# Eight neighbour rows as a third block of the first sample tile's attention

## What was changed

The neighbour tile has eight rows in place of 128: four from each end of the 128. Its `u`, `q` and gates are computed from a copy of those columns (`hN`); `v` and the chunk mixing still use all 128 rows. It has no attention of its own: its queries (`qN`) are a third block (a = 2) of each head in S0's attention, so that S0 has 8 x 3 x 18 = 432 steps, 144 of them with eight query rows. Behind S0's attention the merge of the neighbour tile runs, then S0's. S0's rows are loaded into `z` ahead of time and made into `hT` in the neighbour tile's projections. The first four pieces of keys and values are issued in P1's merge. Keys and values are passed over four times instead of five.

```diff
+NBR = 8
+    xb += [z[:, i * 2048:(i + 1) * 2048].bitcast(F32) for i in range(NT)]
+    hN = cvs[:, :].bitcast(BF16).rearrange("p (k t) -> p k t", k=8)
+    uN = ones_bf[:, 0:4 * NBR].rearrange("p (g t) -> p g t", g=4)
+    qN = badF[:, 0:4 * NBR].bitcast(BF16).rearrange("p (h t) -> p h t", h=NH)
+    bN = vg[:, 0, 0:NH * NBR].rearrange("p (h t) -> p h t", h=NH)
...
-    mix.append(dict(kind="nb", T=128, nt=1, ci=1, src=xs[2048:2176, :], roff=2048, nsub=1, Tq=128, nst=18))
+    mix.append(dict(kind="nb", T=NBR, nt=1, ci=1, src=xs[2048:2176, :], roff=2048, nsub=0, Tq=NBR, nst=18))
...
-        mix.append(dict(kind="s", ..., nsub=2, Tq=256, nst=18))
+        mix.append(dict(kind="s", ..., nsub=2 if i else 3, Tq=256, nst=18))
...
         def projections(t, late):                      # TensorE
-            h = hT[:, :, 0:Tn]
+            h = hN[:, :, :] if t is NBT else hT[:, :, 0:Tn]
...
+            if t is NBT:
+                for s in range(NT):
+                    trans()
...
             def scores(i):
                 h, a, k = steps[i]
+                Tq = NBR if a == 2 else t["Tq"]
...
-                                     rhs=qT[r, h, a * Tq:(a + 1) * Tq], start=True, stop=True)
+                                     rhs=qN[r, h, :] if a == 2 else qT[r, h, a * Tq:(a + 1) * Tq], start=True, stop=True)
...
-                            j = e.matmul(out=PB[4 + s][:, mm * 129:(mm + 1) * 129], lhsT=pT[(a0 + i) % 4][:, mm, kt * Tq + s * 128:kt * Tq + s * 128 + 128], rhs=V,
+                            j = e.matmul(out=PB[4 + s][0:R, mm * 129:(mm + 1) * 129], lhsT=pT[(a0 + i) % 4][:, mm, kt * Tq + s * 128:kt * Tq + s * 128 + R], rhs=V,
...
         for m, t in enumerate(mix):                    # every engine's program
             projections(t, mix[m - 1] if m and not t["fill"] else None)
+            if t is NBT:
+                continue
             attention(t)
+            if t is S0:
+                merge(NBT, None)
             merge(t, mix[m + 1] if m + 1 < len(mix) else None)
...
         def merge(t, nxt):                             # SyncE
...
+            if nxt is NBT:
+                tables(S0["roff"], T, [("av", S0["a0"])])
...
+                for s in range(NT):
+                    e.dma_start(out=xb[NSLOT + s], in_=S0["src"][s * 128:(s + 1) * 128, :]).then_inc(sem["xz"], 16)
+                for p in range(4):
+                    piece(n("pc"))
             if nxt:
                 weights(ticks["pre", nxt["m"]])
```

More of the change, by code:

```diff
@@ L218, in build_program @@
     for m, t in enumerate(mix):
-        t["late"] = mix[m - 1] if t["fill"] else None
-        t["parts"] = t["late"]["nt"] + 4 + 1 + (NFC + 2) * 4 + 9 * 5 if t["fill"] else 0
+        t["late"] = mix[m - 1] if t["fill"] and t is not S0 else None
+        t["parts"] = (t["late"]["nt"] if t["late"] else 0) + 4 + 1 + (NFC + 2) * 4 + 9 * 5 if t["fill"] else 0
     def due(t, i):
@@ L241, in build_program @@
     for m, t in enumerate(mix):
-        if t["fill"]:
+        if t["fill"] and t is not S0:
             for s in range(NT):
                 add_x("y", t["fill"]["f"], s)
-        if m + 1 < len(mix):
+        if t is NBT:
+            for s in range(NT):
+                add_x("y", 0, s)
+        elif m + 1 < len(mix):
             for s in range(mix[m + 1]["nt"]):
@@ L441, in filler @@
         def filler(t):
-            for s in range(t["late"]["nt"]):
+            for s in range(t["late"]["nt"] if t["late"] else 0):
                 trans(fbank)
@@ L452, in finish @@
         def finish(t, q):
-            ns = t["ns"]
+            ns, F, R = t["ns"][q], t["F"][q], t["rows"][q]
             k = n("bt")
-            F = ns * q + t["F0"]
             fbank(("bt", k), "bT", k + 1)
@@ L495, in values @@
                 h, a, k = steps[i]
+                q = i // nst
+                ns, R = t["ns"][q], t["rows"][q]
+                Tq = ns * R
                 if k == 0:
-                    F = ns * (i // nst) + t["F0"]
+                    F = t["F"][q]
                     for s in range(ns):
@@ L547, in merge @@
                     wdone(i, "p_" + name, w.at(name))
-                    if g == 0 and name == "ga":
-                        finish(t, NH * t["nsub"] - 1)
+                    if g == 0 and name == "ga" and t is not S0:
+                        u = S0 if t is NBT else t
+                        finish(u, NH * u["nsub"] - 1)
+                if g == 1 and t is S0:
+                    trans()
                 if g == 1 and nxt:
@@ L824, in projections @@
                     vss(k0 + s - 2)
+            if t is NBT:
+                for s in range(NT):
+                    evac(hT, s, scA, 0, 1, [norm_release(3)])
             if t["kind"] == "p":
@@ L897, in copies @@
                 w.wait_ge("av", a0 + q + 1)
-                for s in range(t["ns"]):
-                    F = t["ns"] * q + s + t["F0"]
+                for s in range(t["ns"][q]):
+                    F = t["F"][q] + s
                     if F >= 4:
@@ L907, in attention @@
                         x = a0 + i
+                        Tq = NBR if t["steps"][i][1] == 2 else t["Tq"]
                         w.wait_ge("p_s", x + 1)
@@ L938, in merge @@
                         e.activation(out=buf[:, blk, 0:Tn], in_=PB[psb[name, k]][:, 0:Tn], func=AF.Tanh, scale=0.5).then_inc(sem[name], 1)
+                if g == 1 and t is S0:
+                    h2_evac(NBT, 0)
                 if g == 1 and nxt:
@@ L1148, in projections @@
             free_temps()
+            if t is NBT:
+                w.wait_ge("xTa", uend["pre", 2] // 2)
+                w.wait_ge("xTd", (uend["pre", 2] + 1) // 2)
+                e.tensor_copy(out=hN[:, :, :].rearrange("p k (b c) -> p k b c", b=2),
+                              in_=hT[:, :, 0:128].rearrange("p k (b c) -> p k b c", b=32)[:, :, 0:32:31, :]).then_inc(sem["hN"], 1)
             for _ in range(4):
@@ L1170, in projections @@
                     w.wait_ge("th_u", k + 1)
-                    e.scalar_tensor_tensor(out=uT[:, blk - 1, 0:Tn], in0=tq[:, 0:Tn], scalar=1.0, in1=src, op0=ALU.add, op1=ALU.mult).then_inc(sem["uT"], 1)
+                    e.scalar_tensor_tensor(out=(uN if t is NBT else uT)[:, blk - 1, 0:Tn], in0=tq[:, 0:Tn], scalar=1.0, in1=src, op0=ALU.add, op1=ALU.mult).then_inc(sem["uT"], 1)
             if late:
@@ L1204, in projections @@
                                       in_=PB[psb["vt", 8 * NS1 + k]].rearrange("p (h e) -> p h e", h=4)).then_inc(sem["vp"], 1)
+            if t is NBT:
+                for s in range(2):
+                    normed(("pre", 3, s))
+                for s in range(NT):
+                    evac(hT, s, scA, 0, 1, [norm_release(3)])
+                    if s + 2 < NT:
+                        normed(("pre", 3, s + 2))
             if not t["fill"]:
@@ L1221, in gated @@
             w.wait_ge("uT", w.at("u"))
-            e.scalar_tensor_tensor(out=uT[:, g, 0:Tn], in0=pb[:, 0:Tn], scalar=0.25, in1=uT[:, g, 0:Tn], op0=ALU.mult,
-                                   op1=ALU.mult).then_inc(sem["aT"], 1)
+            if t is NBT:
+                u, mixd = two(uN[:, g, :]), ends(pb[:, 0:128])
+            else:
+                u, mixd = uT[:, g, 0:Tn], pb[:, 0:Tn]
+            e.scalar_tensor_tensor(out=u, in0=mixd, scalar=0.25, in1=u, op0=ALU.mult, op1=ALU.mult).then_inc(sem["aT"], 1)
         def filler(t):
-            for s in range(t["late"]["nt"]):
+            for s in range(t["late"]["nt"] if t["late"] else 0):
                 late_norm(t["late"], s)
@@ L1333, in merge @@
                     e.tensor_tensor(out=mT[:, g * 4 + blk, 0:Tn], in0=tga[:, blk, 0:Tn], in1=tgb[:, blk, 0:Tn], op=ALU.add).then_inc(sem["mT"], 1)
+                if g == 0 and t is S0:
+                    h2_evac(NBT, 0)
+                    normed(("pre", 4, 1))
                 if g == 0 and nxt:
@@ L1638, in filler @@
             yield
-            for s in range(t["late"]["nt"]):
+            for s in range(t["late"]["nt"] if t["late"] else 0):
                 yield
-            edges(t["late"])
+            if t["late"]:
+                edges(t["late"])
             for g in range(4):
@@ L1655, in attention @@
                 if 0 <= x < N and x % nst == nst - 1:
-                    for s in range(ns):
+                    for s in range(t["ns"][x // nst]):
                         F = n("F")
@@ L1662, in attention @@
                         root(st[:, c + 3:c + 4], st[:, c + 4:c + 5], 128, EPS, "frs")
-                if left and i % (N // 2) == 3:
+                if left and i % (24 if t is S0 else N // 2) == 3:
                     more(1)
@@ L1801, in tables @@
                 w.wait_ge("rpB", 4 * (r - 1))
-            e.dma_start(out=rC[r % 2][:, 0:cols], in_=ropeC[:, off:off + cols]).then_inc(sem["rope%d" % (r % 2)], 16)
-            e.dma_start(out=rS[r % 2][:, 0:cols], in_=ropeS[:, off:off + cols]).then_inc(sem["rope%d" % (r % 2)], 16)
```

(52 more changed lines are left out.)

136 lines of the change are left out of this document (80 added, 56 removed).

## The computation

```python
def trunk_layer(x, cond, ctx_k, ctx_v, rope, p, lam_init):
    mod = silu(cond) @ p["w_ada"] + p["b_ada"]
    sh1, sc1, g1, sh2, sc2, g2 = split(mod, 6)
    h = rmsnorm(x, p["g_pre_mix"]) * (1 + sc1) + sh1
    u, va, q, k, v, ga, gb = split(h @ p["w_in"])
    a = chunk_gmlp(gelu(u), rmsnorm(gelu(va)), w_s, b_s)      # 128-position chunks
    o = diff_attention(rope(q), concat(ctx_k, rope(k)), concat(ctx_v, v), lam)
    merged = sigmoid(ga) * (a @ w_a) + sigmoid(gb) * (rmsnorm(o) @ w_b)
    x = x + g1 * rmsnorm(merged @ w_o)
    h = rmsnorm(x) * (1 + sc2) + sh2
    a, g = split(h @ p["w_up"])
    a = depthwise_conv(a, width=3)          # needs h of the row before and of the row behind
    return x + g2 * rmsnorm((gelu(a) * g) @ p["w_down"])
```

## Baseline

| | before |
|---|---|
| median of 3 runs | 3295.83 us |
| the profiled execution's own time | 3303.18 us |
| span of its slowest core (core 1) | 3301.2 us |
| TensorE matmul busy | 2806.5 us, 85% |
| ScalarE busy | 1953.6 us, 59% |
| VectorE busy | 1492.6 us, 45% |
| read from and written to device memory | 468.33 and 88.75 MB |
| neighbour tile's attention (profiled core) | 888 to 987 us |
| first sample tile's attention | 1080 to about 1457 us |

### Its profile

How to read it: one execution, slowest core, us unless ns; L and a number is a source line. 1 busy time by engine, 2 the same in 40 slices (tenths; PEclk the granted TensorE clock), 3 DMA queues, 4 the chain that set the end, 5 groups by cost and what they waited for, 6 DMA issues and landing times.

```text
span 3301.2 us, 70842 instructions; the slowest of 8 cores (3268.5 to 3301.2 us)
## 1 busy us (share of the span) xinstructions
PE 2806.5 (85%) x24388; PEld 1564.0 (47%) x24388; DVE 1492.6 (45%) x3670; ACT 1953.6 (59%) x2945; POOL 543.3 (16%) x1084
## 2 busy tenths in 40 slices
PE   2588886878486899989899979799998899998998
PEld 1244433433354555544555544555553455553443
DVE  1354426554313455226555225545324555324865
ACT  1343334442472888763888762878873688872643
POOL 2243303121101100012100012100001211001111
PEclk9799996978797999999999999899999899999999
DMA  9899797765877233255233244223235324244453
GB/s 170 216 226 192 142 202 191 218 178 144 224 203 212 106 110 123 92 169 173 81 123 123 92 156 172 101 91 126 82 117 207 115 91 139 91 138 147 163 193 116
DMA packets 134014, 491.67 MB, mean 149 GB/s; under 512 B 16064, under 2 KB 43200, under 8 KB 106944
## 3 DMA queue, kind: packets, MB, share of 16 engines
q1 hardware_dynamic: 129488, 439.43, 41.2%
q0 software_dynamic: 4176, 47.71, 10.1%
HBM read 468.33 MB, written 88.75 MB: 169 GB/s over the span
## 4 chain that ended last, share of the span: by engine, by line
PE 60%; DVE 10%; issue 8%; ACT 7%; DMA 7%; POOL 3%; SPq 3%; DVEq 0%; ACTq 0%; POOLq 0%
PE B L511 16%; PE S L490 9%; PE B L589 8%; PE S L359 6%; PE B L359 6%; PE B L661 5%; ACT pTf L911 4%; PE B L365 3%; PE S L365 3%; DMA xb<-xs 2%; DMA ring<-Wscr 2%; DVE tb L1415 1%; DMA KV<-Vscr 1%; ACT junk L750 1%; POOL st L1561 1%
## 5 line engine op out<-in xcount | busy, mean ns | idle before, releaser
L911 ACT ACTIVATE pTf<-S 128x1024 bf16<-128x1024 f32 (+1 forms) x1328 | 1223.8, 978 | 244.9 <-PE S L490 241.5
L511 PE MATMUL B<-KV,pTf 128*128 128x129 bf16 x10048 | 719.2, 225 | 5.7 <-ACT ov L902 2.8
L511 PEld LDWEIGHTS B<-KV,pTf 128*128 128x128 bf16 x10048 | 597.4, 100 | 151.9 <-issue 145.9
L490 PE MATMUL S<-qT,KV 64*128 64x256 bf16 (+1 forms) x5312 | 445.7, 274 | 137.3 <-ACT pTf L911 88.7
L589 PE MATMUL B<-h2f,ring 128*128 128x512 bf16 x1752 | 440.7, 382 | 18.6 <-DVE z L1383 18.6
L490 PEld LDWEIGHTS S<-qT,KV 64*128 64x128 bf16 x5312 | 189.0, 95 | 439.7 <-issue 408.8
L1559 POOL TENSOR_SCALAR st<-st 128x1 f32<-128x1 f32 x356 | 90.6, 254 | 1554.0 <-DVE ov L1281 1289.8
L1561 POOL TENSOR_TENSOR st<-st,mhalf 128x1 f32<-128x1 f32 x356 | 229.2, 644 | 53.8 <-POOL st L1559 1.8
L589 PEld LDWEIGHTS B<-h2f,ring 128*128 128x128 bf16 x1752 | 158.0, 98 | 151.9 <-issue 22.5
L359 PE MATMUL S<-hT,ring 128*128 128x512 bf16 (+1 forms) x1024 | 222.3, 377 | 5.6 <-ACT hT L779 3.2
L750 ACT ACTIVATE junk<-xb 128x1024 bf16<-128x1024 f32 x82 | 86.6, 1056 | 226.1 <-DMA xb<-xs 161.3
(11 more groups left out here) (193 smaller groups left out, 3387.9 us busy)
## 6 DMA issues: line engine op xcount, KB each, us to landing
ring<-Wscr SPq DMA_DIRECT2D x182, 1024.0 KB, 5.9
KV<-Vscr SPq DMA_DIRECT2D x120, 390.0 KB, 4.2
KV<-Kscr SPq DMA_DIRECT2D x120, 384.0 KB, 3.4
xb<-xs SPq DMA_DIRECT2D x66, 512.0 KB, 8.3
Wscr<-w_t POOLq DMA_DIRECT2D x27, 1024.0 KB, 15.1
X1scr<-xb SPq DMA_DIRECT2D x24, 512.0 KB, 9.7
xb<-X1scr SPq DMA_DIRECT2D x24, 512.0 KB, 6.9
Vscr<-KV SPq DMA_DIRECT2D x9, 1040.0 KB, 17.3
```

The costliest lines, as they stand in the source:

```text
L490: j = e.matmul(out=PB[2 * P + mm][:, kt * Tq:(kt + 1) * Tq], lhsT=K[r, c0 + kt * 128:c0 + kt * 128 + 128], rhs=qT[r, h, a * Tq:(a + 1) * T ...
L511: j = e.matmul(out=PB[4 + s][:, mm * 129:(mm + 1) * 129], lhsT=pT[(a0 + i) % 4][:, mm, kt * Tq + s * 128:kt * Tq + s * 128 + 128], rhs=V, ...
L911: e.activation(out=pT[x % 4][:, :, 0:2 * Tq], in_=S[x % 2][:, :].rearrange("p (m c) -> p m c", m=2)[:, :, 0:2 * Tq], func=AF.Exp, scale=0. ...
```

## On the chip

Faster: a run takes 0.5% less time than it did.

The change makes the kernel slightly faster: 3281.94 us (median of 5 runs) against 3296.0 us, ratio 0.995 with a 95% interval of 0.9928 to 0.9973. By the ratio that is 16.5 us of the 45 us that were forecast. (Some runs of every kernel here, 3386.18 us among those of this one, fall in a slower state of the chip that has nothing to do with the change; the medians count them, the ratios leave them out.) The profiled execution took 3279.26 us, its slowest core 3277.3 us.

A forecast was written before the change was run, and what follows sets the result against it. Transfers and latency, not arithmetic, were taken to bound the stretch before the sample tile's attention, TensorE that attention. Terms: -160 + 80 (eight-row steps) + 38 (neighbours' merge) - 3 (hidden transfers) = -45 us, so 3251 us, range 3212 to 3288.

The forecast's parts named there:

- The stretch before the sample tile's attention is held up by transfers and latency, and shrinks by 160 us: From the first context tiles to the sample tile's attention: transfers and latency bound it; attention starts at about 920, not 1080 us.
- The stretching of the context tile's merge by 10 us: Second context tile's merge: transfers pulled into it were expected to stretch it by about 10 us.
- TensorE idle for 10.4 of the 46 us: Before the neighbours' attention, while their queries are moved and keys fetched: TensorE said to idle 10.4 of 46 us.
- the score matmuls load 128x128 weights: Eight-row steps in the sample tile's attention: score matmuls shrink to eight columns but still load 128x128 weights.
- The merge of the neighbours costs 38 us, 3 of them given back: Neighbours' merge: about 38 us, some 3 us back because stores and loads at the attention's end hide behind it.
- 144 eight-row steps cost 0.55 us each, 80 us: Sample tile's attention, TensorE 93% busy: 144 added eight-row steps cost nearly their full 0.55 us each, 80 us.
- a round trip of 1.2 us per small step: Eight-row steps: scores-exponential-values uncovered, 1.2 us each, 173 us in all, about 3344 us; slower by over 0.2%: chance 0.07.

## Afterwards

### Why the forecast gain came out at a third

The main cause: moving the neighbours' attention into that of the first sample tile saved 166 us ahead of it, but the eight-row steps did not cost only their matmuls there. They cost 106 us where 80 were forecast, and 51 of the 106 were no work of theirs. With two changes to the order of the surrounding work (transposes issued later, feed-forward kept out of the eight-row steps) the same attention took 430.6 instead of 481.7 us and the kernel 3228.6 us, 2.1% under the kernel before. In stages, -166 + 106 + 34 + 10 = -16 us were measured where -160 + 80 + 35 = -45 us were forecast; the 10 us are from later stages that the forecast left at nothing.

- *The stretch before the sample tile's attention is held up by transfers and latency, and shrinks by 160 us.* Right: 166.0 us. From there the 99 us stage, its keys and values (20 MB less read) and the merge are gone. The stretching of the context tile's merge by 10 us did not come: TensorE's last matmul in it stood 121.6 us behind the first exponential of that tile's attention in both kernels. The forecast calls TensorE idle for 10.4 of the 46 us ahead of the neighbours' attention; these 10.4 us are its busy time, so it was idle for 35.6. It also has the score matmuls load 128x128 weights; their rows show 64 x 128. Neither is a term of the sum.
- *The merge of the neighbours costs 38 us, 3 of them given back.* Right: this stretch grew by 33.8 us. The neighbours' merge took 39.5 us on the slowest core, a stage of transfers at 284 GB/s with TensorE busy for 12.6 us; the sample tile's merge and the next projections behind it took 112.0 instead of 116.3 us, so about 4 us came back.
- *144 eight-row steps cost 0.55 us each, 80 us.* This is the step that failed. It measured 106 us, 0.74 us a step. As a count of TensorE's work it looks good, 74 us more busy time, but that is partly luck: with both reorderings the busy time grew by 55 us only. The other 19 us are, by estimate, half the 18.6 us that the lower clock was granted for longer, and 66 more stops of TensorE, each of which counts 0.16 us of the last matmul's end as busy. Missing was the idle time, 35 us more. The forecast treated a stage in which TensorE is 93% busy as one where work is simply added. But other tasks are placed there by step number, and a third of the steps had become much shorter (18 of them take 8.9 us at best, against some 23 us for 18 steps of 256 queries):
  - The transposes of a block stood six steps behind it. Six 256-query steps give VectorE and GpSimd time for the scaling; six eight-row steps do not. TensorE waited up to 2.8 us in a head, and in four to six of the eight heads the granted clock then stood at 0.50 for 3.4 or 6.8 us. Issuing the transposes eight steps later gave 22 us. The time at the lower clock fell by 16 us with it, and TensorE's busy time in those blocks by 7 us (0.88 us in each of eight); the rest is idle time. The Trainium skill, "TensorE: Matmul & The Clock Gate", section "Terms", prices time at half clock at about half of it. By that the 16 us make 8 of the 22 us, an estimate, and the 7 us of the trace agree with it.
  - The feed-forward parts were spread evenly over 432 steps instead of 288. Pairs of 256-query steps without one are then limited by ScalarE, whose two exponentials take 2.05 us against TensorE's 1.56 us. Keeping the parts in the 256-query steps gave a further 29 us once the transposes were out of the way. 18 of these are idle time. The remaining 10 us are busy time and match, by the same estimate, 60 stops of TensorE fewer.
- *What would make it slower: a round trip of 1.2 us per small step.* It did not happen: without feed-forward work between them 18 eight-row steps took 8.87 us, 0.49 us each. The round trip is close all the same. With half of the value matmuls left out, a block of 18 steps became only 0.24 us shorter, and two steps took 0.70 us, all of it scores, exponential and back; with all of them two steps took 0.74 to 0.79 us of TensorE's own work.
- Behind these stages another 10 us were lost that no term of the sum had; their cause is not known. The stage medians add up to -16 us, as the ratio of the timed runs gives (0.995, so -16.5 us). The cores with the longest spans in the two profiled executions differ by 24 us, since the one before was profiled at 3303.18 us, above its median.

The kernel with both reorderings came out at 3228.6 us, by its ratio (0.9786) some 70 us under the kernel before. The 45 us forecast thus stood between what the change gave as made and what it gave with the order around it mended. That both figures lie on either side of it is no merit of the forecast, which had no term for the order.

### What to carry to other kernels

If work of another size is put into a software pipeline, every distance that is counted in steps (transposes so many steps behind, feed-forward so much per step) has to be counted again in time: 51 us of a 106 us cost hung on two such constants. A full engine is not a reason to leave its idle time out of the sum: 20.5 us of it became 55.5 us.

### What the hardware showed that I had not expected

- TensorE's clock turned a short wait into a long one: 2.0 us of waiting, then 7 us at 1.2 GHz, four 512-column matmuls in 1.86 instead of 1.05 us.
- The clock also fell without any wait of that length: with half of the value matmuls left out of eight-row steps without feed-forward between them, it went to 0.50 in the second half of the block, in the first seven heads with no gap above 0.31 us just before it but one of 0.50 us on one core. What sets this off stays open: TensorE's busy time there was 3.58 of 4 us, against 3.53 with all the value matmuls, where the clock stayed up. Less work made the attention 11 us longer (441.9 against 430.6 us), 66 us of it at the lower clock against 5.
- Busy time of TensorE hides stops: a value matmul counts 0.22 us where its successor starts after 0.057 us, so 60 stops fewer took some 10 us off it, by estimate.
- Value matmuls with 8 rows of output and 129 columns cost TensorE what those with 128 rows do: 49.0 us for 576 against 47.8 us. Score matmuls of 8 columns instead of 128 fell only from 41.5 to 20.3 us.
